# Where VectorE makes the first two low parts of expert 0's weights: ahead of the routing's short last steps, or behind them

### Which function is being tuned?

```python
logits = x.astype(jnp.float32) @ w_router.astype(jnp.float32) + b_router.astype(jnp.float32)
top_val, top_idx = lax.top_k(logits, TOP_K)
gates = jax.nn.softmax(top_val, axis=-1)
...
def expert_block(args):
    xb, e = args
    hid = xb @ w_gu[e] + b_gu[e]
    return clamped_swiglu(hid) @ w_dn[e] + b_dn[e]
```

### Which lines change?

The two calls `lo(0, 0)` and `lo(0, 1)` move behind the short steps. Nothing else is touched; the instructions are the same in number and kind.

```diff
-            lo(0, 0)
-            lo(0, 1)
             mine.settle()
             mine(nc.vector.tensor_tensor(gates[:], top[:, :, 0:TOPK], top[:, :, 0:1].to_broadcast([P, TILES, TOPK]),
                                          ALU.subtract), gate_in)
...
             mine(nc.vector.tensor_copy(n_extra[:], extra[1][0:1, E - 1:E]))
             mine(nc.vector.tensor_scalar(any_extra[:], extra[1][0:1, E - 1:E], 1.0, None, ALU.min), extra_known)
+            lo(0, 0)
+            lo(0, 1)
+
             def places_beyond(mine):
```

### What does the profiler show before the change?

One profiled execution on the slowest core, in us unless ns is written; L12 is line 12 of the kernel. 1 busy time (PEld: TensorE's weight loads), 2 busy tenths in 40 slices (PEclk: granted clock), 3 DMA queues, 4 the chain that ended last, 5 costly groups with the idle time before them and its releaser, 6 DMA issues. The chain is left out here.

```text
span 1492.5 us, 21068 instructions
## 1 busy us (share of the span) xinstructions
PE 1431.0 (96%) x6853; PEld 1168.5 (78%) x6853; DVE 1240.5 (83%) x1059; ACT 1039.8 (70%) x978; POOL 206.0 (14%) x270
## 2 busy tenths in 40 slices
PE   5989996899999999999999999999999999999996
PEld 5768774688888888888888888888888888888674
DVE  4337846799999899999999999899999999998976
ACT  5468613577777777777777777777777777777654
POOL 6000014301111111111111111111111111110000
PEclk9999997899999999999999999999999999999998
DMA  9023423799999999999999999999999999998631
GB/s 329 26 68 104 169 86 150 295 414 398 377 381 369 377 377 371 385 380 362 379 375 369 370 376 374 368 371 381 371 380 374 373 375 378 375 377 291 237 132 43
DMA packets 109048, 465.88 MB, mean 312 GB/s; under 512 B 19434, under 2 KB 25074, under 8 KB 76250
## 3 DMA queue, kind: packets, MB, share of 16 engines
q1 hardware_dynamic: 93482, 445.24, 78.3%
q0 software_dynamic: 14912, 18.94, 3.6%
q10 hardware_dynamic: 624, 1.31, 0.3%
HBM read 457.50 MB, written 24.96 MB: 323 GB/s over the span
## 5 line engine op out<-in xcount | busy, mean ns | idle before, releaser
L1653 DVE TENSOR_TENSOR pair_lo<-w_slot,pair_hi 128x2048 fp32r<-128x2048 f32 x384 | 870.8, 2290 | 99.8 <-ACT pair_hi L1186 99.8
L1186 ACT ACTIVATE pair_hi<-w_slot 128x2048 fp32r<-128x2048 f32 x384 | 737.4, 1922 | 238.1 <-PE bank L2315 168.5
L2312 PE MATMUL bank<-pair_hi,xg_hi 128*128 128x512 f32 x1024 | 279.9, 396 | 1.8 <-issue 1.8
L2312 PE MATMUL bank<-pair_hi,xg_lo 128*128 128x512 f32 x1024 | 275.4, 391 | 0.0
L2315 PE MATMUL bank<-pair_lo,xg_hi 128*128 128x512 f32 x1024 | 274.9, 391 | 0.0
L2312 PEld LDWEIGHTS bank<-pair_hi,xg_hi 128*128 128x128 f32 x1024 | 191.3, 189 | 47.9 <-issue 10.0
L2312 PEld LDWEIGHTS bank<-pair_hi,xg_lo 128*128 128x128 f32 x1024 | 193.5, 189 | 40.8
L2315 PEld LDWEIGHTS bank<-pair_lo,xg_hi 128*128 128x128 f32 x1024 | 192.9, 188 | 40.0
L2333 PE MATMUL bank<-pair_hi,aT_hi 128*128 128x512 f32 x496 | 135.8, 396 | 0.0
L2338 PE MATMUL bank<-pair_lo,aT_hi 128*128 128x512 f32 x496 | 133.0, 390 | 0.0
L2333 PE MATMUL bank<-pair_hi,aT_lo 128*128 128x512 f32 x496 | 132.9, 390 | 0.0
(11 more groups left out here) (350 smaller groups left out, 1459.2 us busy)
## 6 DMA issues: line engine op xcount, KB each, us to landing
w_slot<-in_w_gu SPq DMA_DIRECT2D x256, 1024.0 KB, 7.0
w_slot<-in_w_dn SPq DMA_DIRECT2D x128, 1024.0 KB, 7.1
raw<-in_w_in SPq DMA_DIRECT2D x3, 2048.0 KB, 22.6
y_in<-expert_rows SPq DMA_DIRECT2D x3, 2048.0 KB, 10.8
raw<-in_w_o SPq DMA_DIRECT2D x2, 2048.0 KB, 8.9
raw<-in_w_ple_gate SPq DMA_DIRECT2D x2, 2048.0 KB, 12.4
uq<-in_x_prompt SPq DMA_DIRECT2D x4, 512.0 KB, 8.1
x_rows<-in_x_prompt SPq DMA_DIRECT2D x4, 512.0 KB, 5.2
```

The source lines that it names most:

```text
L1186: nc.scalar.activation(pair_hi[pair(b, k)][:], w_slot[k + down][:], ACT.Copy).then_inc(hi_ready, 1)
L1653: mine(nc.vector.tensor_tensor(pair_lo[pair(b, k)][:], w_slot[k + down][:], pair_hi[pair(b, k)][:].bitcast(F32), ALU.subtract), lo_ready)
L2312: nc.tensor.matmul(bank[:, n, :], x[:, c, :], w_hi[:, n * CB:(n + 1) * CB], start=False, stop=False)
```

### How fast was the old version?

| what | value |
|---|---|
| median of 3 runs | 1495.93 us (1495.89, 1495.93, 1500.62) |
| span of the profiled execution | 1492.5 us |
| TensorE matmul busy | 1431.0 us (96%) |
| VectorE busy | 1240.5 us (83%) |
| ScalarE busy | 1039.8 us (70%) |
| GpSimd busy | 206.0 us (14%) |
| mean granted TensorE clock | 0.981 |

### What did the forecast say?

TensorE was taken to set the pace, so block 0's start counts: 2.0 us less on the path, 0 for the rest. Span 1492.5 becomes 1490.5, plus 3.4 to the median gives 1493.9 us; range 1491.0 to 1497.9.

### Did it help?

The edit hardly moved the run time (-0.16%).

The change took 1493.62 us (median of 20 runs, 1491.93 to 1495.92) against 1495.78 us of the kernel before beside it (20 runs): a ratio of 0.9984, 95% interval 0.9977 to 0.999. The prediction was 1493.9 us. The sum came out; two of its terms did not, and they cancelled. The profiled execution has a span of 1492.0 us and a time of 1493.36, so its time lies 1.4 us above its span.

A forecast was written before the change was run, and what follows sets the result against it.

The forecast's parts named there:

- Short steps earlier: VectorE's short steps before block 0 run from about 253.75 to 255.45; worth nothing by itself.
- Low parts later: VectorE's two low parts run from about 255.4 to 259.9 instead of 253.6 to 258.1; nothing on the path.
- `ones_r` as a cap: VectorE's fill, needed before block 0's turn, still ends at 259.98 and caps what the gather can bring.
- The gather freed: GpSimd's gather for block 0, no longer held by low parts, takes 1.06 us and is issued at 254.70 instead of 259.04.
- The first rival: Block 0's gather is not freed, its 5.40 us having another cause; 1495.9 us, chance 0.10.
- The landing: Block 0's gathered rows land between 257.8 and 261.6; the middle, 259.7, was taken.
- second rival: Block 0's rows wait behind expert 0's loads and land at 261.1 to 261.6; 1495.2 us, chance 0.10.
- TensorE starts 2.0 us earlier: Block 0's turn moves from 262.10 to 260.1, its first product from 266.58 to 264.6.
- The clock, taken as 0: TensorE's low-clock stretch at block 0 moves along with the earlier start at the same length; 0 us.
- as short as the later one: Bound for block 0's slow clock stretch: if as short as the one after the next stall, gain grows by 1.2.
- GpSimd behind the gather: The eight scatters end 1 us earlier than before; block 1's bias and rows stay hidden.
- The third rival: Block 1's rows become the bound and the kernel is slower, up to 1497.9 us; chance 0.08.

The follow-up runs named there:

- e1c: Kernel before, with a fill of xg_lo and `ones_r` (with its waits) put ahead of the two low parts, short steps still behind them; 1493.76 us.
- e3: The change, with the last two of expert 0's loads (2 MB) held back until block 0's rows have landed; 1492.79 us.
- e9: The change, with 14 idle TensorE products behind the counts, while it waits for block 0's rows; 1495.08 us.
- e5: Kernel before, low parts still ahead, with the last two of expert 0's loads held until block 0's rows have landed; 1498.92 us.
- e6: e4, plus block 1's bias issued before fetching its rows and expert 0's down weights loaded only behind block 1's rows; 1496.71 us.
- e4: The change, with expert 0's last two loads held behind block 0's rows and `ones_r` filled ahead of the low parts; 1498.07 us.
- e1b: Kernel before, with two fills of zeros on VectorE put ahead of the low parts; 1496.27 us.
- e10: e3, plus 24 small idle TensorE products while it waits for block 1's low part; 1491.75 us, ratio 0.9965.
- e2: The change, with the fill of `ones_r` moved ahead of the two low parts; 1494.53 us.
- e7: Kernel before, with one low part left ahead of the short steps and the other moved behind them; 1493.19 us.

### Why the prediction came out, step by step

The time came out by luck: the gather was freed as forecast, but its rows gave about half of the 2.0 us, and a term that had been taken as 0, the clock, gave the other half.

1. *Short steps earlier*, worth nothing: right, and shown by e1c, where they are late and the time is the change's.
2. *Low parts later*: right; 255.98 to 260.45, and nobody waits for them.
3. *`ones_r` as a cap*: its place was right (260.59, with `idx_in` 0.65 us later than in the first profile), but it did not bind in the change. In e3, with the rows early, it did.
4. *The gather freed*: right in its cause. It takes 1.07 us. The first rival is out: the same first gather of the program takes 5.40 and 5.41 us with both low parts beside it, 3.20 with one, 1.07 with none. Of the two things that the Trainium skill says in "SBUF — State Buffer", section "Who interferes with whom", the contention rule agrees with these gathers, though the gather of 5.40 us waited for two low parts and not for one instruction; the probe by which tensor_tensor leaves a GpSimd DMA alone does not agree: the measurement decides. **The landing was wrong.** "I take the middle, 259.7": it came at 261.9, which is 261.2 on the first profile's clock (0.65 us less), near the late end of the bounds, 261.6. This is the second rival's mechanism, which had a chance of 0.10: expert 0's loads ran on to nearly 260 (share 0.79 in the slice from 259). E3 shows the loads to be what holds the rows: 4.0 us with 2 MB less.
5. *TensorE starts 2.0 us earlier*: about half of it came, as a consequence of step 4. The turn moved by 0.8 and 1.1 us. The 4.48 us from the turn to the first product were right in every profile but e9's.
6. *The clock, taken as 0*: wrong: it was worth 1.1 us. I moved the low stretch along unchanged; the rise came 3.4 us behind the first product instead of 5.8. From the first product to block 1's turn there are 23.46 and 23.49 us instead of 24.60 and 24.64: 1.1 us won. That is the "as short as the later one" bound, which I had worked out as 1.2 and not taken. Steps 5 and 6 together are 1.9 to 2.2 us at block 1's turn, where I had 2.0 and 0. Which of the rises a kernel gets is open. Counted from `idx_in`, the clock rises at 19.8 to 20.1 us in the three profiles with the first gather held for 5.4 us (before, e5), at 16.4 to 17.1 in eight profiles with a shorter one, and at 12.8 and 13.3 in those of e6 and e4 (e9, with its idle products, at 6.8); e1b is among the eight although its first product is not earlier than before.
7. *GpSimd behind the gather*: the last scatter ends at 271.52, which is 18.2 us behind `idx_in` instead of 19.0: 0.75 us earlier, where I took 1; a scatter was held for 4.30 us by both low parts. Block 1's bias and rows stayed hidden, as said. The third rival did not happen here, but e4, e6 and e9 show how near it was: there TensorE was done with block 0's gate and up products 1.9 to 3.5 us earlier than in the change, and waited for block 1's rows.

The sum went from span to median with 3.4 us. A run's time is 1.4 us above its own span in every profile that has both, so 2.0 us of the 3.4 were the difference between one run and the median; and the span itself came to 1492.0, not 1490.5. Of these 1.5 us, 0.65 lie ahead of `idx_in` and 0.8 behind the turn of block 2, where nothing was touched (1173.25 and 1173.03 us in the two profiles of the change, 1172.44 and 1172.31 before); why is open.

What I took as fixed is the second low stretch. From the turn of block 1 to that of block 2 it takes 27.4 us without one (e10), 28.8 to 28.9 with 3.4 us of it (six profiles, in none of which TensorE waits for block 1's rows), 30.3 to 30.4 with 6.8 (the second profile of the change, e1b, e2): 1.5 us more each time, two thirds of the change's whole gain, and it falls differently in two executions of the same kernel. By these profiles it is one source of the scatter between runs; the routing, which ends up to 2.3 us earlier or later, is another. The Trainium skill, "TensorE: Matmul & The Clock Gate", section "Part 1: The HAM clock gate", says that the moment of the rise differs between runs of one kernel; the second stretch agrees (3.4 and 6.8 us), while the rise in block 0 came at the same place in both profiles of either kernel (5.8 and 5.9, 3.4 and 3.4 us). What decides the rise's exact moment stays open: an earlier start of block 0 comes with an earlier rise in the change, not in e3 when set against the change, and in e1b the earlier rise comes without an earlier start. Also open is why the rows of the change land 1.9 us behind 260, when the DMA engines are already mostly free (share 0.29 and 0.08): e3 tells that the loads ahead matter, not which of their queue entries.

### What carries over to other kernels?

An instruction that lasts long on GpSimd for no reason of its own may be held by VectorE's long two-input steps beside it; move those behind it, look whether another such instruction then falls on them (block 1's gather in e5 and e9), and count the gain only up to the next thing that the same wait hides (here the loads, then `ones_r`, then the next block's rows). Before taking a start that moves as a shift of everything behind it, look at the granted clock on both sides of each stall: where a stall ends can be worth as much as how long it is. And where TensorE waits for a short while in a dense stretch, idle products on data that is there can keep its clock, if the work behind them isn't bound by another engine.

### What did the runs show of the hardware?

- At the place of the change, GpSimd instructions that met low parts ended 0.9 to 1.0 us behind the end of the last of them: 0.96 for the gather before (two low parts) and for that of e7 (one), 0.93 for the scatter of e1c and 0.88 for that of the change (two). Elsewhere some got through behind the first of several in a row: in the earlier trace rows the scatter of 266.98 ended 0.79 us behind the first of two, the gather of 295.70 0.99 us behind the first of four. What decides between the two is open. The scatter of e1b was held even though it began at 257.18, ahead of the first low part at 257.93.
- The rows of an early gather landed no later when its issue ended 2.1 us later, as long as the loads ahead of them were the same: block 0 was turned 8.24 us behind `idx_in` in e1c and 8.25 in e7, at 8.61 and 8.71 in the change.
- 14 idle products in front of a stage brought the clock to the upper level 5.1 us ahead of its first product (e9). With 24 small ones of 2.9 us in a wait of 2.95 us no low stretch followed (e10); in the nine profiles with this wait unfilled and no wait for block 1's rows, one of 3.4 or 6.8 us did. E10 was profiled once.
